# A hybrid decoder block on one core: the second norm by row tiles, the recurrence's start reordered, one square root for the key norm, the first expert transfers moved

## The diff under test

- `rwkv_inputs`: the inverse norm of the keys was a logarithm per tile and one exponential, all ahead of the sigmoids; now the first sigmoids and copies come first, then one square root of all tiles, and VectorE takes a reciprocal and a product per tile. A one-column exponential follows the last tile.
- `rwkv_recurrence`: two memsets go behind the first scales, which no longer wait for the tables; each of GpSimd's 16 multiplies waits for the last level of a chunk, two per chunk from chunk 1 on.
- `mix_and_residual`: squares, root, reciprocal and the scaled row tile (with the gain in the same instruction) are made tile by tile, and each tile of the residual is stored at once. `second_norm` keeps the transposes, the copy to the high part, the low part read from PSUM, and the split of the first expert weights, whose transfer is issued first.
- `peer_retrieval`: hidden products 0 and 1 come before the queries of head 0; the last head's last dot products follow its picks. The residual's store is waited for here.
- `gate_matrix` and `experts`: the first chunk's three transfers are issued at the end of the gate matrix, into the one-hot buffers; the wait for all hidden stores moves into the experts' queue.

```diff
             link = Chain(dve, steps)
-            dve.wait_ge(kk_raw, NP4)
-            dve.wait_ge(inverted, NP4 + 1)
-            link(nc.vector.tensor_tensor(kk[:], kk[:], rn[:], ALU.mult))
...
+                if m == 0:
+                    dve.wait_ge(kk_raw, NP4)
+                    dve.wait_ge(rooted, 1)
+                link(nc.vector.reciprocal(rn[:, m], rn[:, m]))
+                link(nc.vector.tensor_tensor(kk[:, m], kk[:, m], rn[:, m], ALU.mult))
                 link(nc.vector.tensor_tensor(ka[:, m], kk[:, m], am, ALU.mult))
...
-            for m in range(NP4):
-                act.wait_ge(bounded, m + 1)
-                nc.scalar.activation(rn[:, m], rn[:, m], ACT.Ln).then_inc(inverted, 1)
-            act.wait_ge(inverted, NP4)
-            nc.scalar.activation(rn[:], rn[:], ACT.Exp, scale=-0.5).then_inc(inverted, 1)
             for m in range(NP4):
...
+                if m == 0:
+                    act.wait_ge(bounded, NP4)
+                    nc.scalar.activation(rn[:], rn[:], ACT.Sqrt).then_inc(rooted, 1)
+            nc.scalar.activation(keep["eps"][:, 4:5], keep["eps"][:, 3:4], ACT.Exp)
...
+                pool.wait_ge(offs, (level_number(1 + i // 2, NLEV - 1) + i % 2) * 2 + 1)
                 if i > 0:
                     pool.wait_ge(gates_scaled, i)
                 nc.gpsimd.tensor_tensor(zG[:, i], zG[:, i], rstd[:, N_META:T], ALU.mult).then_inc(gates_scaled, 1)
...
-            act.wait_ge(started, 2)
             scale(0, 0)
-            nc.scalar.activation(last[:], L[:, :, bass.ds(C - 1, NCH, step=C)], ACT.Exp).then_inc(started, 1)
+            nc.scalar.activation(last[:], L[:, :, bass.ds(C - 1, NCH, step=C)], ACT.Exp).then_inc(last_made, 1)
...
             nc.vector.memset(ex[:, :, 2, :, 0:1], 1.0).then_inc(started, 1)
-            nc.vector.memset(ST[:], 0.0).then_inc(started, 1)
             nc.vector.memset(ps[32:64, 0:3], 0.0).then_inc(started, 1)
-            nc.vector.memset(ps[32:64, 4:7], 0.0).then_inc(started, 1)
-            dve.wait_ge(loaded, 48)
...
+            dve.wait_ge(started, 1)
             scale(0, 0, 0)
             scale(0, 0, 1)
+            nc.vector.memset(ps[32:64, 4:7], 0.0).then_inc(started, 1)
+            nc.vector.memset(ST[:], 0.0).then_inc(started, 1)
+            dve.wait_ge(loaded, 48)
             order(lambda c, b: None, prepare, level, recur)
 
         @block.tensor
         def _(pe):
-            pe.wait_ge(started, 4)
+            pe.wait_ge(started, 2)
...
+                if c == 0:
+                    pe.wait_ge(started, 3)
...
-        sq = sb("b_sq", [P, 2, D])
+        sq = yc[:].rearrange("p (a b) t -> p a (b t)", a=2)
-        ysq = sq[:].rearrange("p a (b t) -> p (a b) t", t=SEQ)
+        ysq = rt
...
+            sp.wait_ge(branch, KD)
+            sp.dma_start(g2, d["g2_rows"]).then_inc(g2_in, 16)
+            for i in range(NQ):
+                sp.wait_ge(h2_done, 2 * i + 2)
+                sp.dma_start(keep["H2"][:, i], acc[:, i]).then_inc(keep["h2_stored"], 16)
...
+            act.wait_ge(y_ready, NP4)
             for i in range(NQ):
                 act.wait_ge(h2_done, 2 * i + 2)
                 if i >= 2:
                     act.wait_ge(ms_done, i - 1)
-                else:
-                    act.wait_ge(var, NP4)
-                nc.scalar.activation(sq[:, i % 2], acc[:, i], ACT.Square,
-                                     accum_out=keep["ms"][:, 0, i:i + 1]).then_inc(ms_done, 1)
-            act.wait_ge(ms_done, NQ)
-            nc.scalar.activation(keep["ms"][:, 1], keep["ms"][:, 0], ACT.Sqrt, bias=keep["eps"][:, 0:1],
-                                 scale=1.0 / D).then_inc(ms_done, 1)
+                nc.scalar.activation(sq[:, i % 2], acc[:, i], ACT.Square, accum_out=ms[:, 0, i:i + 1]).then_inc(ms_done, 1)
+                act.wait_ge(ms_done, i + 1)
+                nc.scalar.activation(ms[:, 1, i:i + 1], ms[:, 0, i:i + 1], ACT.Sqrt, bias=keep["eps"][:, 0:1],
+                                     scale=1.0 / D).then_inc(ms_rooted, 1)
...
+            def normalise(i):
+                dve.wait_ge(ms_rooted, i + 1)
+                nc.vector.reciprocal(ms[:, 0, i:i + 1], ms[:, 1, i:i + 1]).then_inc(inverted, 1)
+                dve.wait_ge(inverted, i + 1)
+                out = xn[:, i] if i < ND else keep["x2t"][:]
+                nc.vector.scalar_tensor_tensor(out=out, in0=acc[:, i], scalar=ms[:, 0, i:i + 1], in1=g2, op0=ALU.mult,
+                                               op1=ALU.mult).then_inc(normed, 1)
+
             for n in range(2 * NQ):
                 dve.wait_ge(wout_done, n + 1)
                 o = acc[:, n // 2, n % 2 * 512:n % 2 * 512 + 512]
                 nc.vector.tensor_tensor(o, ps[:, 4 + n % 4], o, ALU.add).then_inc(h2_done, 1)
+                if n % 2 == 0 and n >= 2:
+                    if n == 2:
+                        dve.wait_ge(g2_in, 16)
+                        dve.wait_ge(gated_done, KD)
+                    normalise(n // 2 - 1)
+            normalise(NQ - 1)
...
-            sp.dma_start(g2, d["g2_rows"]).then_inc(g2_in, 16)
+            sp.dma_start(uraw[0], d["u"][0]).then_inc(u_in[0], 16)
+            sp.dma_start(uraw[1], d["u"][1]).then_inc(u_in[1], 16)
+            for b in range(2):
+                sp.dma_start(keep["q_wraw"][:, b], d["w_q"][b]).then_inc(keep["q_w_in"][b], 16)
             for name in ("subk", "iota16", "iota128"):
                 sp.dma_start(keep[name][:], d[name]).then_inc(keep["tables_in"], 16)
-            sp.dma_start(keep["uraw"][0], d["u"][0]).then_inc(keep["u_in"][0], 16)
-            for b in range(2):
-                sp.dma_start(keep["q_wraw"][:, b], d["w_q"][b]).then_inc(keep["q_w_in"][b], 16)
-            for m in range(1, USLOT):
-                sp.dma_start(keep["uraw"][m], d["u"][m]).then_inc(keep["u_in"][m], 16)
-            sp.dma_start(keep["H2"], acc[:]).then_inc(stored, 16)
-            sp.wait_ge(stored, 16)
+            for m in range(2, USLOT):
+                sp.dma_start(uraw[m], d["u"][m]).then_inc(u_in[m], 16)
...
+            pool.wait_ge(u_hi, 1)
+            nc.gpsimd.tensor_tensor(ul[0], uraw[0], uh[0].bitcast(F32), ALU.subtract).then_inc(u_lo, 1)
 
         @block.scalar
         def _(act):
             for k in range(KD):
                 act.wait_ge(turned, k + 1)
-                nc.scalar.activation(xT[:, k], ps[:, k % NBANK], ACT.Copy, scale=cols[:, C_G2 + k:C_G2 + k + 1]).then_inc(gained, 1)
+                nc.scalar.copy(x2h[:, k], ps[:, k % NBANK]).then_inc(x_hi, 1)
+                if k == 2:
+                    act.wait_ge(u_in[0], 16)
+                    nc.scalar.copy(uh[0], uraw[0]).then_inc(u_hi, 1)
 
         @block.vector
         def _(dve):
-            nc.vector.reciprocal(ms[:, 0], ms[:, 1]).then_inc(inverted, 1)
-            dve.wait_ge(inverted, 1)
-            for i in range(NQ):
-                nc.vector.tensor_scalar(xn[:, i], acc[:, i], ms[:, 0, i:i + 1], None, ALU.mult).then_inc(scaled, 1)
             for k in range(KD):
-                dve.wait_ge(gained, k + 1)
-                nc.vector.tensor_copy(x2h[:, k], xT[:, k]).then_inc(x_hi, 1)
                 dve.wait_ge(x_hi, k + 1)
-                nc.vector.tensor_tensor(x2l[:, k], xT[:, k], x2h[:, k].bitcast(F32), ALU.subtract).then_inc(x_lo, 1)
-            dve.wait_ge(g2_in, 16)
-            nc.vector.tensor_tensor(x2t[:], xn[:, ND], g2, ALU.mult).then_inc(x2t_done, 1)
+                nc.vector.tensor_tensor(x2l[:, k], ps[:, k % NBANK], x2h[:, k].bitcast(F32), ALU.subtract).then_inc(x_lo, 1)
 
         @block.tensor
         def _(pe):
-            pe.wait_ge(scaled, NQ)
             for k in range(KD):
                 if k >= NBANK:
-                    pe.wait_ge(gained, k - NBANK + 1)
+                    pe.wait_ge(x_lo, k - NBANK + 1)
                 for i in range(NQ):
-                    mm = nc.tensor.transpose(ps[:, k % NBANK, i * P:i * P + P], xn[:, i, k * P:k * P + P], keep["ident"][:])
+                    rows = xn[:, i] if i < ND else x2t[:]
+                    mm = nc.tensor.transpose(ps[:, k % NBANK, i * P:i * P + P], rows[:, k * P:k * P + P], keep["ident"][:])
                 mm.then_inc(turned, 1)
...
+            split_hi(act, 1)
             for b in range(2):
                 split_w(0, b)
-            for m in range(2):
-                split_hi(act, m)
+            act.wait_ge(keep["h2_stored"], 16 * NQ)
...
+            split_lo(dve, 1)
             for b in range(2):
                 split_w(0, b)
-            for m in range(2):
-                split_lo(dve, m)
...
+                if h < PH - 1:
+                    last_dots()
...
+                if h == PH - 1:
+                    last_dots()
...
+            for m in range(2):
+                product(pe, m)
             for b in range(2):
                 project(0, b)
...
-                    product(pe, h * UPH + j)
+                    if h * UPH + j >= 2:
+                        product(pe, h * UPH + j)
...
```

(86 more changed lines are left out.)

33 lines of the change are left out of this document (13 added, 20 removed).

## What the kernel has to compute

```python
z = rmsnorm(h, norm1_g) @ w_in                       # attention, recurrence, gates
kk = kk / jnp.maximum(jnp.sqrt(jnp.sum(kk * kk, axis=-1, keepdims=True)), 1e-12)
a = jax.nn.sigmoid(a0 + ad @ a_up)
...                                                  # delta-rule scan over tokens
mixed = gate_fox * (y_fox @ w_branch_fox) + gate_rwkv * (y_rwkv @ w_branch_rwkv)
h = (h + mixed @ w_out)[:, N_META:]
xn = rmsnorm(h, norm2_g)
# peer: q = xn @ w_q, scores, two top-16, 16 experts per head and token
h = h + sum(gate * gelu(u[ids] @ xn) * v[ids])
```

## The kernel as it stood

| what | value |
|---|---|
| median of 3 runs | 1996.72 us (1993.13 to 1997.27) |
| the profiled execution | 1999.89 us, its span 1998.1 us |
| TensorE busy | 1902.7 us (95%) |
| VectorE, ScalarE, GpSimd busy | 1466.9, 759.8, 355.6 us |
| TensorE's longest wait from 330 to 480 us, but for the first of the recurrence | 4.6 us, lora_w_ps L822 for ScalarE's r_L L783 |
| 345 to 376 us: TensorE busy, VectorE busy | 31.00 of 31 us, 16.37 us |
| 440 to 550 us: TensorE busy, VectorE busy | 106.74 of 110 us, 70.70 us |
| 800 to 1200 us: TensorE busy, VectorE busy | 400.00 of 400 us, 381.13 us |
| VectorE multiply of 128x528 by line 756 | 707 ns |
| VectorE's scale of 128x192 by line 1026 at 400.85 us, GpSimd done | 0.35 us |
| expert weights to h_uraw, issue to landing (median) | 5.7 us |
| ScalarE's table load at the recurrence's start (L970) | 1.28 us |

### One profiled run, no edit

How to read it: one execution, slowest core, us unless ns; L and a number is a source line. 1 busy time by engine, 2 the same in 40 slices (tenths; PEclk the granted TensorE clock), 3 DMA queues, 4 the chain that set the end, 5 groups by cost and what they waited for, 6 DMA issues and landing times. The chain is left out here.

```text
span 1998.1 us, 35028 instructions
## 1 busy us (share of the span) xinstructions
PE 1902.7 (95%) x13809; PEld 1661.0 (83%) x13809; DVE 1466.9 (73%) x3142; ACT 759.8 (38%) x1166; POOL 355.6 (18%) x336
## 2 busy tenths in 40 slices
PE   8999998799999599999999998999779999999999
PEld 8999886578854399999999998999668888888887
DVE  5353334556652357999999999999878888888887
ACT  5322445222250233433433433677523333333332
POOL 2001100300000003223222320000422222322221
PEclk9999998899999799999999999999989999999999
DMA  4232101100040437678767875286889999999996
GB/s 157 85 92 68 43 22 64 54 3 4 4 169 0 161 104 264 237 293 328 264 235 299 328 258 193 70 242 209 277 310 350 339 339 335 350 341 338 336 337 252
DMA packets 175684, 407.25 MB, mean 204 GB/s; under 512 B 16800, under 2 KB 100000, under 8 KB 174752
## 3 DMA queue, kind: packets, MB, share of 16 engines
q1 hardware_dynamic: 132608, 255.96, 37.5%
q0 software_dynamic: 39744, 144.72, 19.3%
q10 hardware_dynamic: 3168, 4.33, 0.6%
HBM read 358.77 MB, written 46.14 MB: 203 GB/s over the span
## 5 line engine op out<-in xcount | busy, mean ns | idle before, releaser
L89 PE MATMUL eo_ps<-vh,e_wh 128*128 128x512 f32 x768 | 300.6, 391 | 12.7 <-DVE e_wl L2028 12.7
L91 PE MATMUL eo_ps<-vl,e_wh 128*128 128x512 f32 x768 | 300.2, 391 | 0.0
L90 PE MATMUL eo_ps<-vh,e_wl 128*128 128x512 f32 x768 | 300.1, 391 | 0.0
L1977 ACT CAST vh<-vraw 128x1024 fp32r<-128x1024 f32 x128 | 134.2, 1048 | 329.7 <-PE eo_ps L91 320.2
L1635 POOL DMA_INDIRECT g_stage<-in_u_rows,gidx x112 | 136.6, 1220 | 677.0 <-DVE gidx L1731 523.3
L2019 DVE TENSOR_TENSOR vl<-vraw,vh 128x1024 fp32r<-128x1024 f32 x128 | 156.8, 1225 | 78.1 <-ACT vh L1977 78.0
L1994 POOL DMA_INDIRECT e_rows<-in_v,gidx x128 | 135.4, 1058 | 392.5 <-DVE e_acc_t L2008 356.3
L89 PE MATMUL h_ps<-x2h,h_uh 128*128 128x384 f32 x520 | 180.8, 348 | 2.5 <-DVE h_ul L1488 2.5
L89 PEld LDWEIGHTS eo_ps<-vh,e_wh 128*128 128x128 f32 x768 | 145.1, 189 | 43.5 <-DVE vl L2019 10.0
L91 PE MATMUL h_ps<-x2l,h_uh 128*128 128x384 f32 x520 | 174.9, 336 | 0.0
L90 PE MATMUL h_ps<-x2h,h_ul 128*128 128x384 f32 x520 | 174.6, 336 | 0.0
(11 more groups left out here) (309 smaller groups left out, 4215.2 us busy)
## 6 DMA issues: line engine op xcount, KB each, us to landing
vraw<-in_v SPq DMA_DIRECT2D x128, 512.0 KB, 6.7
g_stage<-in_u SPq DMA_DIRECT2D x63, 512.0 KB, 7.1
e_hid<-HID_scratch SPq DMA_DIRECT2D x128, 192.0 KB, 7.0
h_uraw<-in_u SPq DMA_DIRECT2D x45, 512.0 KB, 5.7
wraw<-in_w_z SPq DMA_DIRECT2D x43, 512.0 KB, 3.5
HID_scratch<-h_hid SPq DMA_DIRECT2D x106, 192.0 KB, 4.1
G_scratch<-g_stage SPq DMA_DIRECT2D x16, 1024.0 KB, 12.0
gm<-G_scratch SPq DMA_DIRECT2D x128, 128.0 KB, 5.4
```

Source lines behind the costliest of these rows:

```text
L89: nc.tensor.matmul(out, a[0], b[0], start=start, stop=False)
L90: nc.tensor.matmul(out, a[1], b[0], start=False, stop=False)
L91: return nc.tensor.matmul(out, a[0], b[1], start=False, stop=stop)
L1977: nc.scalar.copy(vh[:, c % WSLOT], vraw[:, c % VSLOT]).then_inc(v_hi, 1)
```

## Measured

The kernel now needs 1.0% less time.

The changed kernel takes 1973.56 us, the median of 4 runs (1972.94 to 1976.64), against 1994.93 us for the kernel before measured with it: a ratio of 0.9898, 95% interval 0.9877 to 0.9918, so 21.4 us less. Measured once more, beside the kernel before again, it took 1972.55 us against 1997.13 us (ratio 0.9881, 0.9864 to 0.9897). The profiled execution took 1973.14 us, its span is 1971.3 us. That of before took 1999.89 us, above its median, so the two traces differ by more (26.8 us) than the medians do.

The account below looks back on a forecast made before the run. The prediction took TensorE, busy 95% of the span, to bound the kernel, so only its stops count. Savings of 11 + 7.5 - 1 + 3.5 + 1.5 + 4.5 = 27 us gave 1970 us, range 1959 to 1982.

Parts of the forecast that it names:

- the stretch from the mixing to the retrieval: Between last `w_out` sum and first query matmul: tiles scaled during `w_out`, residual's store no longer awaited, products from 682; minus 11 us.
- way to a slower kernel: VectorE bounds the retrieval, handing back 11 us; spread multiplies cost 17 us, reciprocals 5 us; about 2003 us; chance of slower 0.03.
- The recurrence's inputs: Before the recurrence: TensorE's 4.6 us wait for the first sigmoid mostly goes; minus 3.5 us.
- slack: In the recurrence's inputs: VectorE has room for the added reciprocals, being busy 16.37 of 31 us while TensorE is busy throughout.
- The recurrence's start: Scales take 0.35 us without table load and GpSimd overlap, TensorE begins near 382, not 387.50; with next splits minus 7.5 us.
- 1 us back: In the recurrence: the spread GpSimd multiplies fall mostly beside VectorE work that reads PSUM, so they cost 1 us.
- the next splits: Splits following the recurrence's start also gain, counted within its minus 7.5 us.
- The last picks: They come earlier, of a 4.8 us wait, but the dot products still end the block; minus 1.5 us.
- The first expert chunk: At the experts' start: of a 9.7 us wait, over half is a transfer now issued early; minus 4.5 us.

## Afterwards

### Why the prediction was near, and which steps of it missed

I had forecast 1970 us by a sum of minus 27 us over five places where TensorE stood still; the kernel took 1973.56 us, 21.4 us less than before. The main cause was named rightly, and three of the five terms had the wrong size. That the total came near is in part luck: one term was about 5 us too small, two others together 7 to 9 us too large.

**The main cause: the stretch from the mixing to the retrieval, forecast at minus 11 us.** With the second norm alone changed the kernel took 1986.21 us in place of 1997.90, 11.7 us less. The stretch from the last `w_out` matmul to the first large product fell from 27.7 to 13.1 us. The wait for the residual's store is the larger part of it: with the tiles still normalised one by one, but the 2 MB stored at once and waited for, the first large product came 10.2 us later and the span was 10.0 us longer. It took both halves, though: in the kernel before the norm's arithmetic ended only about 6 us ahead of the store, so the store taken away alone would have given about 6 us, an estimate from the trace that no run tested. The first products came earlier than I had estimated (12.5 us after the last sum, not 15.5), since the first expert weights landed 3.5 us after their issue and not 5.7. Part of the gain was given back in a place I had not looked at. Hidden products 0 and 1 are now computed ahead of the queries, so product 2 comes earlier, and it waits for a buffer that ScalarE frees only behind its other work. The timeline of the changed kernel:

```profile
...
688.46 0.58 ACT L1612 COPY g_hot<-qs_ps 128x512 f32<-128x512 f32 x1 [0.36 <-PE qs_ps L1784]
...
688.94 1.05 ACT L1497 CAST q_uh<-g_stage 128x1024 fp32r<-128x1024 f32 x1
...
689.89 1.05 ACT L1599 CAST q_wh<-g_stage 128x1024 fp32r<-128x1024 f32 x1
...
690.95 1.28 ACT L1503 ACT_TABLE_LOAD   x1
...
692.25 0.49 ACT L1503 ACTIVATE h_hid<-h_ps 128x384 f32<-128x384 f32 x1
...
692.88 0.64 PE L89 MATMUL h_ps<-x2h,q_uh 128*128 128x384 f32 x1 [4.46 <-ACT h_hid L1503]
...
```

ScalarE makes two copies of scores, two splits and a table load before the first `h_hid`, and TensorE waits 4.46 us for it; from 690 to 697 us the granted clock is 0.76 of full speed. It is the order of ScalarE's program that costs this: product 0 had ended by 671.2 us, and ScalarE stood idle for 11.36 us until 681.09. After that TensorE is busy in all 400 us from 738 to 1138, as before, and VectorE 379 of them: I had given a way to a slower kernel with VectorE as the new bound of the retrieval, and that did not come about.

**The recurrence's inputs, forecast at minus 3.5 us: too small.** The 4.6 us wait went, as forecast, but I had counted only the wait. Here are TensorE's 10 us around it, in the kernel before and in the changed one:

```profile
...
329.00:339.00 10.00, 7.62 (x15) 4.34 (x16) 7.87 (x8) 4.90 (x7) 0.00 (x0) 0.51 0.01 2
...
```

```profile
...
329.00:339.00 10.00, 10.00 (x45) 6.77 (x44) 8.04 (x7) 6.29 (x7) 0.00 (x0) 1.00 0.00 1
...
```

Before, 15 matmuls in 10 us at a granted clock of 0.51, the level of 1.2 GHz; after, 45 at the 2.4 GHz level. The stretch from the inputs' second head sum (a matmul that adds up within a head) to their last gate matmul shrank by 8.5 us in both profiles, and with this part alone put back the kernel was 6.3 us slower (1978.86 against 1972.55 us). The Trainium skill, "TensorE: Matmul & The Clock Gate", section "Part 1: The HAM clock gate", says that a gate ahead of the array grants 1.2 GHz to an engine that was idle; the rows agree, as the fall comes behind the idle time and is gone where that is gone. What I took as free was not: I had written that VectorE's added reciprocals have slack. They are long:

```profile
...
327.43 1.28 ACT L794 ACT_TABLE_LOAD   x1
...
328.72 1.97 ACT L794 ACTIVATE r_bonus<-r_bonus 128x2112 f32<-128x2112 f32 x1
...
330.82 3.45 DVE L756 RECIPROCAL r_bonus<-r_bonus 128x528 f32<-128x528 f32 x1 [4.96 <-ACT r_bonus L794]
...
```

3.45 us for 128x528, 4.9 times the 0.71 us of a product of that size. From 339.0 to 365.9 us VectorE is busy 26.24 of 26.9 us, TensorE then waits 1.75 us for the last of its products, and from the last gate matmul to the last head sum it is 2.9 us where it was 0.9. That the reciprocals cost several times a multiply was part of my way to a slower kernel; it came true, at 2 us and not the 5 us that I gave it. By the Trainium skill, "VectorE: DVE Perf Modes", section "First, the fixed hardware budget", a reciprocal is an iterative division with a repeat count of 8; the row agrees in kind, with a measured factor of 4.9.

**The recurrence's start, forecast at minus 7.5 us and 1 us back: too large.** TensorE's wait fell from 9.4 to 3.7 us, which is about the 5.5 us I took for it. The reason that I gave was in part wrong: I had held that the scales would be short only without GpSimd's multiplies beside them, but with all 16 multiplies started at once again the wait was 3.7 us as well, and the three scales ahead of TensorE took 0.33 or 0.34 us. Beside them GpSimd's multiply took 2.33 us in place of 1.27. So the spreading was not needed there; what shortened the start is the rest of the change (fewer memsets, no table load and no wait for the tables ahead of the scales, and the short scales themselves), which no run took apart. Of the 2 us for the next splits 1.5 us shows with the multiplies at once (the recurrence took 178.8 us against 180.3 before). Spread over the chunks the multiplies took back four times the 1 us that I took: they stretch VectorE's state update from 0.43 to 1.35 us in eight chunks, TensorE's wait behind it grew from 2.2 to 6.2 us, and the recurrence took 180.6 to 182.8 us. In my way to a slower kernel I had given them 17 us. I had assumed that they fall beside work that reads PSUM; the update's second half reads SBUF twice. The total did not show it: the kernel with the multiplies at once took 1972.85 us, as long as the changed one, since 2.8 us of its lead went again in the first two hidden products, which ran at a granted clock of 0.73. The Trainium skill, "SBUF — State Buffer", section "SBUF: two separate sides", says that GpSimd and such a VectorE operation hold a port pair one after the other; the 0.93 us added beside a multiply of 1.27 us agrees, and so does the multiply that took 2.33 us beside the three scales.

**The last picks, forecast at minus 1.5 us.** The 4.8 us wait is gone, but the dot products behind it make the gate matrix's first matmul wait 5.9 us where it waited 3.4, so the two waits together shrank by 2.2 us. That matmul comes 559.2 and 560.4 us after the first large product, against 562.5 us with this part put back (and the other small parts with it), so 2 to 3 us. No run took it alone, so this term stays an estimate.

**The first expert chunk, forecast at minus 4.5 us: almost nothing was left of it.** The stop at the experts' start shrank by 4.3 us, but the early transfers delayed the weights that the last hidden products wait for, from 6.3 to 9.2 us, and that stage grew by 3.4 us. Without the early transfers the kernel took 1972.50 us, the same time. I had priced the wait that goes and not the transfers that the moved ones meet on the DMA engines, which were busy for 0.97 of that time.

Added up by TensorE's stretches, the traces give 24.3 and 25.9 us in two profiles of the changed kernel where I had 27: about 3.6 us less at the experts and 3 to 5 us less at the recurrence's start, 5 us more in its inputs, and as forecast, within about 1 us, from the mixing to the gate matrix. The medians give 21.4 and 24.6 us, the spans of the two first traces 26.8: 2.4 us of it lies ahead of the recurrence's inputs, and the profiled execution of before was 5 us above its median, which no stretch explains by itself.

### What to carry to other kernels

Price a stop of TensorE with the clock that it costs: read the granted clock of the stretch behind the wait, not the wait alone. When a transfer, a multiply or a product is moved into a place that looks free, look up what else uses the DMA engines, the port or the buffer there: here the early expert transfers gave back nearly all that they had gained, the spread multiplies cost 2 to 4 us of the recurrence and gained nothing at its start, and the early hidden products gave back 4.5 us. And a block that ends on a store's arrival is the first thing to look for: in the changed kernel it would have cost 10 us, with the arithmetic ahead of it shortened as well.

### What the runs showed of the hardware that I had not expected

- A reciprocal of 128x528 f32 on VectorE took 3.45 us, a product of that size 0.71 us.
- In the kernel before TensorE was busy again from 331.4 us on after its 4.6 us wait, and the granted clock of 329 to 339 us was still 0.51: a short wait cost about as much again.
- Three transfers of 0.8 MB in all, issued from another queue and still in flight, made one of 0.5 MB take 9.2 us in place of 6.3.
- Either of the two can lose where VectorE and GpSimd both multiply from SBUF: a state update took 1.35 us in place of 0.43 beside a GpSimd multiply, and a GpSimd multiply 2.33 us in place of 1.27 beside three scales that kept their 0.33 us.
